# Three row tiles in flight in the attention stage of a hybrid decoder layer

## The chip, the cores and the metric

The kernel runs on one core of a Trainium2 chip. The metric is the device time of one execution in microseconds (us), lower is better; times are medians of several runs. A profile is one execution of its own, with its own time.

## What is computed

A decoder layer over 1,024 tokens and 16 prepended meta tokens, width 1024, all in float32 up to the experts. One input projection gives queries, keys and values of a sparse attention (8 heads of 64, 2 key/value heads), the queries, key and weights of its indexer (8 heads of 32), and the inputs of a gated recurrence and of merge gates. The part that the change touches, for one block of 128 query rows:

```python
rel = relu(einsum('bqhd,bkd->bqhk', iq, ik))           # 8 index heads
score = einsum('bqhk,bqh->bqk', rel, iw) * IDX_SCALE   # causal mask, then
_, sel = top_k(score, 256)                             # 256 keys per query
logits = q . k[sel] * scale                            # invalid ones -inf
o = softmax(logits) @ v[sel]                           # 8 heads
```

The layer goes on with the recurrence, the merge of both branches, and a mixture of 32 experts, four for each token.

## The kernel before

The core runs stages one after the other: project (the attention columns of the projection), attention, recurrence, merge, route, experts, combine. The change lies in stage_attention alone.

**Tiles.** The 1,040 rows are padded in front to nine row tiles of 128 (NT = 9, tile 0 holds the 16 meta rows). Tile i sees W[i] = 128 (i+1) − 112 keys: 144 for tile 1, 272, 400, 528, 656, 784, 912 and 1040 for tile 8. Attention runs for tiles 1 to 8. Each engine has a program of its own in order, and semaphores tie them.

**The work of a tile.** VectorE rotates its rows (rope, L558 to L566). GpSimd copies values (L520), the index key four times (L524) and query pairs (L526). TensorE turns queries (L713) and keys, index queries and index key (L717 to L720) through one PSUM bank, ps_t, which ScalarE empties (L641; L644 to L648) and which the turned probabilities (L750, copied at L671) use too. The dictionary number fixes the order in which that bank is used. Index scores: per index head a product on TensorE (L730), a relu on ScalarE (L655) and a weighted addition into score on VectorE (add_head, L577); rel has two buffers, score two (one for each tile parity). Selection (select): 32 rounds of MAX8 and MATCH_REPLACE8 (L586, L587) over W[i] columns mark the 256 largest scores, and L588 writes drop, 0 or −1e30; tile 1, with 144 keys, takes all (L594). Heads: per attention head logits (L740) into three banks of ps_l, mask and row maximum on VectorE (mask_logits, L602, L606), exponential on ScalarE (L661), turned probabilities (turn_probs, L750, groups of four key tiles; the second and third group wait for ScalarE to copy the group before), and attend (L762). After the eighth head VectorE divides by the sums (normalize, L611, L614), and SP stores the tile.

**The order before.** Two tiles are in flight. VectorE in iteration i: rope(i+1), the whole of select(i), then for each head h mask_logits(i, h) and add_head(i+1, h), then normalize(i). TensorE: turn_rows(i+1), which waits for rope and GpSimd's copies, then for each head index_product(i+1, h), logits(i, h), turn_probs(i, h−1), attend(i, h−1). So logits(i, 1) cannot start before mask_logits(i, 0), which follows select(i).

```python
for i in range(1, NT):          # VectorE, before
    if i + 1 < NT:
        rope(i + 1)
    select(i)
    for h in range(ATT_HEADS):
        mask_logits(i, h)
        if i + 1 < NT:
            add_head(i + 1, h)
    normalize(i)
```

**Fills.** The projection's other 4,096 columns are computed in this stage too, as 68 units (512 columns by a row tile) of eight matmuls each, 544 in all. On TensorE fill(i, h, place) (L776) issues a number of them at three places of each head: after the logits, after the turned probabilities, after attend. Each float32 matmul shows as two records. room holds the number for each place, by a hand-made rule: the first place of head 0 gets what should cover select(i) (22 in tile 2, 62 in tile 7, 91 in tile 8), and the rest goes evenly, one or two a place. A unit ends in a copy on ScalarE (take_units, L679) to one of three buffers, and GpSimd stores it (store_unit, L503) and loads the next weight chunk. Units alternate between the third banks of ps_x and ps_l; from first_a_only on (tile 7, whose index scores of tile 8 need the third bank of ps_x) they have one bank only, and from first_last on (tile 8) the first two of ps_x.

**Queues.** SP loads row tile i once keys and copies of tile i−2 are done (L477), then stores att of tile i−3 and 2.4 MB of zeros for a later stage (L485). GpSimd makes the copies of tile i when rope(i) is done, then issues the stores of the units that end in tile i−1 (ended).

## Time and profile before

| | us |
|---|---|
| median of 3 runs | 3144.55 |
| lowest, highest | 3142.1, 3147.8 |
| profiled execution | 3134.41 |
| its span | 3132.8 |
| attention stage in it, from the first transposes to the last attend | 174 to 1107 |
| TensorE busy, whole span | 2638.4 (84%) |
| VectorE busy, whole span | 1923.9 (61%) |
| ScalarE busy, whole span | 1437.3 (46%) |

Times in the trace are us from the span's start. PE is TensorE's matmuls, PEld its weight loads, DVE VectorE, ACT ScalarE, POOL GpSimd; L740 is line 740 of the kernel. A row of a group or wait reads "who, at which line <- whom it waited for: us in total, times, longest us". A windows row has the stretch, its length, then for PE, PEld, DVE, ACT and POOL the busy us and the number of instructions, and last the granted clock of TensorE (1.00 is 2.4 GHz, 0.50 is 1.2 GHz), the busy share of the DMA engines and GB/s. A timeline row has start, length, engine, line, operation, output<-input, shape and count of the merged instructions, and in brackets the idle time before it with what ended it. The digits of a slice row are busy tenths.

### The profile page before, as it was taken

Reading aid. Unit: us, or ns where it says so; the run is one execution under the profiler, and the core shown is the slowest. Engines: PE = TensorE matmul, PEld = TensorE weight load, DVE = VectorE, ACT = ScalarE, POOL = GpSimd, SP = SyncE. Lnnn points to the kernel's source line nnn. Section 1 sums busy time; section 2 is a strip of 40 time slices with the busy share of each in tenths; the row PEclk is TensorE's granted clock in tenths of the full one; section 3 lists DMA queues with packets and bytes.
Section 4 is the critical chain, followed back from the end, with each engine's and each line's share of the span. In section 5 each row is a group of like instructions: output and inputs, shape, how many; then the busy total and the mean of one; then the engine's idle time right before and its main releaser. Section 6 shows DMA issues by size and latency. Waiting matters only on the chain. (4 is left out here: it accounts for less than half of the span.)

```text
span 3132.8 us, 62408 instructions
## 1 busy us (share of the span) xinstructions
PE 2638.4 (84%) x25021; PEld 1998.1 (64%) x25021; DVE 1923.9 (61%) x2664; ACT 1437.3 (46%) x2044; POOL 286.3 (9%) x352
## 2 busy tenths in 40 slices
PE   7948888888889768778997089999999999999960
PEld 6824444445354434434444089999999999999960
DVE  3015674583929243531222468888888899999956
ACT  2012222213130232312222167788888898998951
POOL 0010000000000000000001511111110010000003
PEclk9969899999999955659998589999999999999985
DMA  5172232110110031122221469999999999999957
GB/s 186 53 236 62 86 93 56 47 54 17 54 41 37 14 114 33 50 83 97 81 81 64 166 228 324 329 324 331 345 350 350 355 374 404 400 402 401 403 190 285
DMA packets 172975, 595.13 MB, mean 190 GB/s; under 512 B 21472, under 2 KB 27368, under 8 KB 171816
## 3 DMA queue, kind: packets, MB, share of 16 engines
q1 hardware_dynamic: 140680, 488.03, 42.9%
q0 software_dynamic: 32160, 105.25, 9.6%
q8 instruction: 91, 1.49, 0.2%
q14 instruction: 44, 0.36, 0.0%
HBM read 510.51 MB, written 82.72 MB: 189 GB/s over the span
## 5 line engine op out<-in xcount | busy, mean ns | idle before, releaser
L1820 DVE SCALAR_TENSOR_TENSOR e_w<-e_raw,e_w 128x2048 f16<-128x2048 f32 x384 | 876.1, 2288 | 151.8 <-ACT e_w L1816 147.2
L1816 ACT ACTIVATE e_w<-e_raw 128x2048 f16<-128x2048 f32 x384 | 738.9, 1937 | 139.7 <-PE e_acc L1971 97.9
L1971 PE MATMUL e_acc<-e_xT,e_w 128*128 128x128 f16 (+2 forms) x12288 | 764.0, 224 | 5.6 <-DVE e_w L1820 2.0
L1971 PEld LDWEIGHTS e_acc<-e_xT,e_w 128*128 128x128 f16 x12288 | 754.0, 98 | 7.8 <-DVE e_w L1820 2.4
L1971 PE MATMUL e_acc<-e_a,e_w 128*128 128x128 f16 (+2 forms) x6144 | 385.6, 225 | 3.7 <-DVE e_a L2067 3.7
L1971 PEld LDWEIGHTS e_acc<-e_a,e_w 128*128 128x128 f16 x6144 | 376.8, 98 | 3.9 <-DVE e_w L1820 3.9
L776 PE MATMUL a_ps_x<-a_fw,xnT 128*128 128x512 f32 x560 | 259.0, 602 | 0.0
L776 PE MATMUL a_ps_l<-a_fw,xnT 128*128 128x512 f32 x528 | 249.6, 604 | 7.6 <-ACT a_fst L679 7.6
L602 DVE CUSTOM_DVE_ANT_0 a_lg<-a_ps_l,a_drop 128x144 f32<-128x144 f32 (+7 forms) x64 | 49.6, 775 | 305.6 <-PE a_ps_l L740 305.3
L586 DVE MAX8 a_top<-a_score 128x8 f32<-128x272 f32 (+6 forms) x224 | 189.1, 844 | 7.5
L587 DVE MATCH_REPLACE8 a_score<-a_top,a_score 128x272 f32<-128x272 f32 (+6 forms) x224 | 184.8, 825 | 0.0
L776 PEld LDWEIGHTS a_ps_x<-a_fw,xnT 128*128 128x128 f32 x560 | 103.6, 194 | 103.4 <-issue 102.3
L776 PEld LDWEIGHTS a_ps_l<-a_fw,xnT 128*128 128x128 f32 x528 | 96.7, 194 | 102.2 <-issue 98.3
L300 PE MATMUL p_acc<-p_w,xnT 128*128 128x266 f32 x576 | 130.5, 387 | 0.0
L300 PEld LDWEIGHTS p_acc<-p_w,xnT 128*128 128x128 f32 x576 | 108.5, 189 | 19.8
L1357 PE MATMUL m_ps_o<-w_out,m_mixT 128*128 128x512 f32 x256 | 111.9, 595 | 2.6 <-ACT m_mixT L1390 2.6
L671 ACT COPY a_pT<-a_ps_t 128x512 f32<-128x512 f32 (+3 forms) x112 | 55.4, 495 | 126.5 <-PE a_ps_t L750 126.2
L762 PEld LDWEIGHTS a_ps_o<-a_val,a_pT 128*128 128x128 f32 x704 | 88.2, 196 | 38.2 <-ACT a_pT L671 32.7
L503 POOL DMA_DIRECT2D scratch_proj<-a_fst x68 | 36.9, 542 | 785.0 <-ACT a_fst L679 777.3
L740 PE MATMUL a_ps_l<-a_keyT,a_qT 128*128 128x512 f32 (+4 forms) x224 | 86.6, 506 | 24.0 <-DVE a_mx L602 24.0
L730 PE MATMUL a_ps_x<-a_ikT,a_iqT 128*128 128x512 f32 (+4 forms) x224 | 88.9, 517 | 18.8 <-ACT a_ikT L648 14.1
L655 ACT ACTIVATE a_rel<-a_ps_x 128x144 f32<-128x144 f32 (+7 forms) x64 | 42.4, 663 | 133.5 <-PE a_ps_x L730 133.5
(276 smaller groups left out, 2860.1 us busy)
## 6 DMA issues: line engine op xcount, KB each, us to landing
e_raw<-in_w_gate SPq DMA_DIRECT2D x128, 1024.0 KB, 8.0
e_raw<-in_w_up SPq DMA_DIRECT2D x128, 1024.0 KB, 6.8
e_raw<-in_w_down SPq DMA_DIRECT2D x128, 1024.0 KB, 7.6
scratch_y<-a_start SPq DMA_DIRECT2D x8, 2400.0 KB, 16.8
scratch_proj<-a_fst POOLq DMA_DIRECT2D x68, 256.0 KB, 2.3
a_fw<-in_w_in POOLq DMA_DIRECT2D x8, 2048.0 KB, 8.7
m_gate<-scratch_proj SPq DMA_DIRECT2D x8, 1024.0 KB, 5.0
scratch_y<-e_yr POOLq DMA_DIRECT2D x16, 512.0 KB, 7.7
```

The source lines that it names most:

```text
L300: last = pe.matmul(acc[:, b, 0:CW], xnT[:, k, t * P:(t + 1) * P], w[:, u % 2, k, :], start=(k == 0), stop=(k == KT - 1))
L586: ch.link(dve.max(top8[:, :], s))
L587: ch.link(dve.match_replace(s, top8[:, :], s, TAKEN))
L671: act.copy(pT[:, n % 2, 4 * g:4 * g + k, :], ps_t[:, 0:k * P].rearrange("p (m t) -> p m t", m=k)).then_inc(s_te, 1)
L730: last = pe.matmul(ps_x[:, c // 512, 0:e - c], iqT[:, i % 2, h, :], ikT[:, FRONT + c:FRONT + e], start=True, stop=True)
L740: last = pe.matmul(ps_l[:, c // 512, 0:e - c], qT[:, i % 2, h, :], keyT[:, FRONT + c:FRONT + e], start=True, stop=True)
L762: last = pe.matmul(ps_o[:, h * HD:(h + 1) * HD], pT[:, n % 2, t, :], val[:, t, v:v + HD], start=(t == 0), stop=(t == i))
L776: last = pe.matmul(fill_bank(u), xnT[:, k, t * P:(t + 1) * P], fw[:, c % 2, k, :], start=(k == 0), stop=(k == KT - 1))
L1357: last = pe.matmul(ps_o[:, n, :], mixT[:, k, :], wo[:, k, n * 512:(n + 1) * 512], start=(k == 0), stop=(k == KT - 1))
L1816: act.activation(w[:, n % RING, 0, :, :], raw[:, n % RAW, :, :], ACT.Copy, scale=WS).then_inc(s_hi, 1)
L1820: dve.scalar_tensor_tensor(out=w[:, n % RING, 1, :, :].rearrange("p k f -> p (k f)"), in0=raw[:, n % RAW, :, :].rearrange("p k f -> p (k f ...
L1971: last = pe.matmul(bank[:, o:o + cap], w[:, n % RING, wp, k, f * P:(f + 1) * P], x[:, s * KPB + k, xp, 0:cap], start=first, stop=done)
```

## The change

Three tiles are in flight: heads of tile i, selection of tile i+1, index scores of tile i+2. VectorE's select is cut into eight chunks of four rounds, one after each head's mask_logits; add_head(i+2, h) follows it. The part that writes drop becomes mark(i+1) at the tile's end; normalize(i−1) follows the first mask of tile i, and rope(i+3) sits in the sixth head. Ahead of the loop stand the index scores of tiles 1 and 2. On TensorE turn_rows and on ScalarE take_rows are split into keys (with index queries) of tile i+2, then queries of tile i+1; they come after logits(i, 0). Tile 0's queries are no longer turned. SP stores att, and GpSimd stores the units, one tile later in their loops; GpSimd also waits for the queries' transposes of tile i−2 before it rewrites their buffer. The two bank changes of the fills come one tile earlier (tiles 6 and 7). room comes from a new rule: each head gets time in proportion to its other load, and a third of its fills at each of its places:

| fill matmuls in tile | 1 | 2 | 3 | 4 | 5 | 6 | 7 | 8 |
|---|---|---|---|---|---|---|---|---|
| before | 37 | 35 | 48 | 60 | 70 | 83 | 91 | 120 |
| of these in head 0 | 26 | 22 | 32 | 41 | 49 | 59 | 62 | 91 |
| after | 67 | 60 | 58 | 67 | 76 | 88 | 92 | 36 |
| of these in head 0 | 8 | 7 | 7 | 9 | 10 | 11 | 9 | 4 |

The diff, without its repetitive parts:

```diff
+        heads = [(i, h) for i in range(1, NT) for h in range(ATT_HEADS)]
+
+        def pace(i):
+
+            ahead = W[i + 1] if i + 1 < NT and W[i + 1] > K_SEL else 0
+            index = W[i + 2] if i + 2 < NT else 0
+            taken = W[i] + 400 + 2 * (ROUNDS // ATT_HEADS) * (ahead + 200 if ahead else 0) + (index + 200 if index else 0)
+            return max(taken, 7000), 1.7 * (index + W[i]) + 350 * (i + 1) + 600
+
+        def given(share):
+            return {(i, h): max(0.0, share * pace(i)[0] - pace(i)[1]) / FILL_NS for i, h in heads}
+
+        low, high = 0.0, 8.0
+        for _ in range(40):
+            share = (low + high) / 2
+            low, high = (share, high) if sum(given(share).values()) < UNITS * KT else (low, share)
+        done, owed = 0, 0.0
+        for key in heads:
+            owed += given(high)[key]
+            upto = min(UNITS * KT, round(owed))
+            for place in range(3):
+                room[(*key, place)] = (upto - done) * (place + 1) // 3 - (upto - done) * place // 3
             done = upto
-
-        odd = sum(n for (i, h, place), n in room.items() if i < NT - 1) % KT
-        room[NT - 2, ATT_HEADS - 1, 2] += KT - odd
-        room[NT - 1, 0, 0] -= KT - odd
+        room[NT - 1, ATT_HEADS - 1, 2] += UNITS * KT - done
...
+        first_a_only = min(ended(NT - 3))
+        first_last = min(ended(NT - 2))
...
+        for key in (("k", 0), ("k", 1), ("q", 1), ("k", 2)):
+            number[key] = len(number)
+        for i in range(1, NT):
+            if i + 2 < NT:
+                number["k", i + 2] = len(number)
             if i + 1 < NT:
                 number["q", i + 1] = len(number)
-                number["k", i + 1] = len(number)
-            if i >= 1:
-                for h in range(ATT_HEADS):
-                    for g in range(-(-(i + 1) // 4)):
-                        number["p", i, h, g] = len(number)
+            for h in range(ATT_HEADS):
+                for g in range(-(-(i + 1) // 4)):
+                    number["p", i, h, g] = len(number)
...
+                if i >= 3:
+                    pool.wait_ge(s_t, number["q", i - 2] + 1)
...
-                for u in ended(i - 1):
+                for u in ended(i - 2):
                     store_unit(u)
-            for u in ended(NT - 1):
+            for u in ended(NT - 2) + ended(NT - 1):
...
-            def select(i):
-
+            def select(i, h):
+
+                if i >= NT or W[i] <= K_SEL:
+                    return
                 s = score[:, i % 2, 0:W[i]]
-                dve.wait_ge(s_acc, IDX_HEADS * i)
+                if h == 0:
+                    dve.wait_ge(s_acc, IDX_HEADS * i)
+                for r in range(ROUNDS // ATT_HEADS):
+                    ch.link(dve.max(top8[:, :], s))
+                    ch.link(dve.match_replace(s, top8[:, :], s, TAKEN))
+
+            def mark(i):
...
             for h in range(IDX_HEADS):
                 add_head(1, h)
+                if h == 0:
+                    rope(2)
+            mark(1)
+            for h in range(IDX_HEADS):
+                add_head(2, h)
+                if h == 0:
+                    rope(3)
             for i in range(1, NT):
-                if i + 1 < NT:
-                    rope(i + 1)
-                select(i)
                 for h in range(ATT_HEADS):
                     mask_logits(i, h)
-                    if i + 1 < NT:
-                        add_head(i + 1, h)
-                normalize(i)
+                    if h == 0 and i > 1:
+                        normalize(i - 1)
+                    select(i + 1, h)
+                    if i + 2 < NT:
+                        add_head(i + 2, h)
+                    if h == 5 and i + 3 < NT:
+                        rope(i + 3)
+                mark(i + 1)
+            normalize(NT - 1)
...
-            take_rows(0)
-            take_rows(1)
+            take_keys(0)
+            take_keys(1)
+            take_queries(1)
             for h in range(IDX_HEADS):
                 relu(1, h)
+            take_keys(2)
+            for h in range(IDX_HEADS):
+                relu(2, h)
             for i in range(1, NT):
+                if i + 2 < NT:
+                    take_keys(i + 2)
                 if i + 1 < NT:
-                    take_rows(i + 1)
+                    take_queries(i + 1)
                 for h in range(ATT_HEADS):
-                    if i + 1 < NT:
-                        relu(i + 1, h)
-                    if h == 0:
-                        take_units(i, h, 0)
-                    else:
-                        take_units(i, h, 0)
+                    if i + 2 < NT:
+                        relu(i + 2, h)
+                    take_units(i, h, 0)
+                    if h:
                         take_probs(i, h - 1)
                     exponent(i, h)
...
-            turn_rows(0)
-            turn_rows(1)
+            turn_keys(0)
+            turn_keys(1)
+            turn_queries(1)
             for h in range(IDX_HEADS):
                 index_product(1, h)
+            turn_keys(2)
+            for h in range(IDX_HEADS):
+                index_product(2, h)
             for i in range(1, NT):
-                if i + 1 < NT:
-                    turn_rows(i + 1)
+                if i == NT - 3:
+                    pe.wait_ge(s_fe, first_a_only)
                 if i == NT - 2:
-                    pe.wait_ge(s_fe, first_a_only)
-                if i == NT - 1:
                     pe.wait_ge(s_fe, first_last)
                     pe.wait_ge(s_relu, IDX_HEADS * (NT - 1))
+                logits(i, 0)
+                if i + 2 < NT:
+                    turn_keys(i + 2)
+                if i + 1 < NT:
+                    turn_queries(i + 1)
                 for h in range(ATT_HEADS):
-                    if i + 1 < NT:
-                        index_product(i + 1, h)
-                    logits(i, h)
+                    if i + 2 < NT:
+                        index_product(i + 2, h)
+                    if h:
+                        logits(i, h)
                     fill(i, h, 0)
                     if h:
                         turn_probs(i, h - 1)
```

## Rows read from the trace of the kernel before

**Rows 1.** The page, TensorE's line of the 40 slices (78.3 us each)
```profile
PE   7948888888889768778997089999999999999960
```

**Rows 2.** Windows: tile 6's selection and head stretches, then all from 216 us
```profile
642.00:711.50 69.50, 60.56 (x138) 27.43 (x138) 67.25 (x111) 8.07 (x16) 5.90 (x12) 0.90 0.17 61
711.50:780.30 68.80, 61.28 (x268) 37.50 (x268) 17.92 (x33) 24.09 (x42) 1.62 (x3) 0.98 0.03 12
...
216.00:1107.00 891.00, 774.21 (x2620) 412.49 (x2619) 517.94 (x1021) 202.31 (x412) 49.56 (x98) 0.94 0.16 51
```

**Rows 3.** Waits of TensorE, 216 to 1107 us: total, times, longest
```profile
PE a_ps_t L750 <- ACT a_pT L671: 34.7, 48, 0.7
PE a_ps_t L713 <- issue: 24.6, 6, 4.1
PE a_ps_l L740 <- DVE a_mx L602: 24.0, 7, 6.6
PE a_ps_x L730 <- ACT a_ikT L648: 10.1, 5, 2.0
PE a_ps_t L717 <- ACT a_qT L641: 7.6, 6, 1.3
PE a_ps_l L776 <- ACT a_fst L679: 7.6, 9, 1.4
PE a_ps_o L762 <- ACT a_pT L671: 5.8, 11, 0.7
PE a_ps_x L730 <- issue: 2.1, 1, 2.1
```

**Rows 4.** Timeline: end of tile 5, then the end of tile 6's selection
```profile
645.74 1.09 PE L713 MATMUL a_ps_t<-ident,a_qpair 128*128 128x128 f32 x4 [4.10 <-issue]
...
648.09 0.48 PE L717 MATMUL a_ps_t<-ident,a_rows 128*128 128x128 f32 x1 [1.26 <-ACT a_qT L641]
...
712.58 2.98 PE L740 MATMUL a_ps_l<-a_keyT,a_qT 128*128 128x512 f32 x4 [3.01 <-DVE a_mx L602]
```

**Rows 5.** Timeline of TensorE over one head of tile 6, its first and last rows
```profile
721.27 1.69 PE L730 MATMUL a_ps_x<-a_ikT,a_iqT 128*128 128x512 f32 x4
...
729.06 1.94 PE L776 MATMUL a_ps_x<-a_fw,xnT 128*128 128x512 f32 x4
730.83 0.59 PE L730 MATMUL a_ps_x<-a_ikT,a_iqT 128*128 128x512 f32 x1
```

**Rows 6.** Timeline of TensorE: one unit of fill matmuls in tile 1
```profile
223.30 7.03 PE L776 MATMUL a_ps_x<-a_fw,xnT 128*128 128x512 f32 x16
```

**Rows 7.** Instructions of VectorE by shape: count, busy us, mean ns, idle before
```profile
L586 DVE MAX8 a_top<-a_score 128x8 f32<-128x1040 f32 x32 | 39.8, 1245 | 1.1
...
L586 DVE MAX8 a_top<-a_score 128x8 f32<-128x912 f32 x32 | 35.5, 1111 | 1.1
L587 DVE MATCH_REPLACE8 a_score<-a_top,a_score 128x912 f32<-128x912 f32 x32 | 34.9, 1092 | 0.0
...
L586 DVE MAX8 a_top<-a_score 128x8 f32<-128x272 f32 x32 | 14.2, 445 | 1.1
...
L577 DVE SCALAR_TENSOR_TENSOR a_score<-a_rel,a_iws,a_score 128x1040 f32<-128x1040 f32 x7 | 9.1, 1302 | 0.0
...
L602 DVE CUSTOM_DVE_ANT_0 a_lg<-a_ps_l,a_drop 128x784 f32<-128x784 f32 x8 | 7.8, 975 | 41.9 <-PE a_ps_l L740 41.8
```

**Rows 8.** Loads of row tiles (issue to landing), and the start of the stage
```profile
DMA to landing us min/median/max: 8.0/11.1/20.9
...
208.72 1.09 PE L713 MATMUL a_ps_t<-ident,a_qpair 128*128 128x128 f32 x4 [3.86 <-issue]
...
214.20 1.27 PE L730 MATMUL a_ps_x<-a_ikT,a_iqT 128*128 128x272 f32 x2 [2.01 <-ACT a_ikT L648]
...
215.51 0.40 ACT L655 ACTIVATE a_rel<-a_ps_x 128x272 f32<-128x272 f32 x1 [1.36 <-PE a_ps_x L730]
...
215.75 7.71 PE L776 MATMUL a_ps_l<-a_fw,xnT 128*128 128x512 f32 x16
```

More of the change, by code:

```diff
@@ L401, in stage_attention @@
         room, ends = {}, {}
-        for i in range(1, NT):
-            for h in range(ATT_HEADS):
-                for place in range(3):
-                    room[i, h, place] = 0
-            if W[i] > K_SEL:
-                lasts = ROUNDS * 2 * (W[i] / 0.96 + 200) - (11000 + 5 * W[i] if i < NT - 1 else 2000)
-                room[i, 0, 0] = int(lasts / (1000 if i == NT - 2 else 900))
-            else:
-                room[i, 0, 0] = 24
-        rest = UNITS * KT - sum(room.values())
-        assert rest >= 0
@@ L414, in stage_attention @@
-        heads = list(room)
-        weight = [W[i] + 400 for i, h, place in heads]
-        done = 0
-        for j, key in enumerate(heads):
-            upto = round(rest * sum(weight[:j + 1]) / sum(weight))
-            room[key] += upto - done
-            done = upto
-        odd = sum(n for (i, h, place), n in room.items() if i < NT - 1) % KT
-        room[NT - 2, ATT_HEADS - 1, 2] += KT - odd
-        room[NT - 1, 0, 0] -= KT - odd
+        heads = [(i, h) for i in range(1, NT) for h in range(ATT_HEADS)]
@@ L425, in stage_attention @@
+        odd = sum(n for (i, h, place), n in room.items() if i < NT - 2) % KT
+        room[NT - 3, ATT_HEADS - 1, 2] += KT - odd
+        room[NT - 2, 0, 0] -= KT - odd
+        for place, key in ((0, (NT - 2, 0, 0)), (1, (NT - 2, 0, 1)), (2, (NT - 2, 0, 2))):
+            short = max(0, -room[key])
+            room[key] += short
+            room[NT - 2, 0 if place < 2 else 1, place + 1 if place < 2 else 0] -= short
+        assert min(room.values()) >= 0
         made = 0
-        for key in heads:
+        for key in room:
@@ L477, in _ @@
                 sp.dma_start(rows[:, i % 2, :], scr["proj"][i * P:(i + 1) * P, 0:C_HQ]).then_inc(s_row[i % 2], 16)
-                if i >= 4:
-                    store(sp, i - 3)
+                if i >= 5:
+                    store(sp, i - 4)
                 if i < ZERO_DMAS:
@@ L486, in _ @@
                                  start[0:ZERO_P, 0:D].unsqueeze(1).to_broadcast([ZERO_P, ZERO_N, D])).then_inc(s_zs, 16)
-            for i in range(NT - 3, NT):
+            for i in range(NT - 4, NT):
                 store(sp, i)
```

25 lines of the change are left out of this document (14 added, 11 removed).

## The prediction

> **What bounds the kernel now.** The page comes first. In TensorE's line the slices of the attention stage (the third to the fourteenth, 157 to 1096 us) hold an 8 or a 9, but for a 4 at its start and a 7 at its end [rows 1]. That looks like a TensorE-bound stage with a little slack. The windows show where the slack lies: a tile alternates between a selection stretch (VectorE 67.25 of 69.50 us busy, TensorE 60.56, clock 0.90) and a head stretch (VectorE 17.92 of 68.80 us, TensorE 61.28, clock 0.98) [rows 2]. Over 216 to 1107 us, 891 us, TensorE is busy 774.2 us and VectorE 517.9 us at a mean clock of 0.94 [rows 2]. Neither engine is full in both kinds of stretch, and the two never trade work. The 116.8 us that TensorE idles are broken up by the list of its waits [rows 3].
>
> The timeline of one tile boundary names the stops [rows 4]. After the last attend of tile 5 come normalize and rope on VectorE and the copies on GpSimd, and only at 645.74, after 4.10 us idle, can TensorE turn the queries. It waits 1.26 us for ScalarE's copy of these, then again for that of the keys. At the other end of the selection the fills run out before VectorE is done, and the second head's logits, at 712.58, have waited 3.01 us for the mask of the first [rows 4].
>
> **TensorE must be the bound of each head for the change to pay, so that is checked first.** A head of tile 6 runs from 721.27 to 730.83, 9.56 us, and holds four fill matmuls (eight records, the last four shown) [rows 5]. Sixteen fill records take 7.03 us less a drain, 0.43 us each, so a fill matmul costs 0.86 us [rows 6]. The head's other work is 9.56 − 4 × 0.86 = 6.1 us. The new table gives tile 6 eleven fills a head: 6.1 + 0.2 (index scores of 1040 instead of 912 columns) + 11 × 0.86 = 15.8 us. On VectorE the same head gets four rounds of tile 7, each 1.111 + 1.092 us and 0.15 around them (a value load and a gap), 2.35, so 9.4; its mask, 0.975, with its maximum 1.3; and an addition of 1.302: 12.0 us [rows 7]. Tile 1 has about eight fills, 7.2 us, and 1.5 us of other work on TensorE, against four rounds over 272 columns, twice 0.445 and 0.15 each, 4.2, and 1.4 us on VectorE. Tile 7 has 11.5 fills and 5.2 us beside them (15.1 us) against four rounds over 1040 columns, twice 1.245 and 0.15 each, 10.6, and 1.5. TensorE is ahead by 3 us or more everywhere. A mask that stands behind selection rounds finds VectorE idle when its logits arrive, so its cover is this surplus; without it each head would cost VectorE's 12 us.
>
> **The change part by part, from 216 us on.**
> - Rope of tile i+3 moves into the sixth head of tile i, so the stop before the queries' transposes goes: 24.6 us in six [rows 3]. Its rows are loaded a tile ahead; the slowest such load took 20.9 us [rows 8], against a tile of over 70 us. Next latest are GpSimd's copies: they stand behind the unit stores of the tile before, and are done about 3 us after a tile's last fill where a unit ends there (the unit's copy, a store's issue and the copies themselves, and their handovers). TensorE has 3.5 us or more of transposes, attend and logits in between. I take 0; the other end is the whole stop, 4.1 us in six.
> - The selection no longer ends in a wait of logits: 24.0 us in seven [rows 3]. In its place stands the surplus above. Zero, at most 0.7 us a head (below).
> - The two halves of a tile's transposes change places. The pair of waits, 7.6 and 10.1 + 2.1 us, becomes one, of the keys' copy, 2.0 us a tile [rows 3]. The one of tile 1 falls in the start below, five stay: −19.8 + 10.2 = −9.6 us.
> - The clock. A clock of 0.94 over 891 us, with levels of 1.0 and 0.5 (2.4 and 1.2 GHz), is 0.06 × 2 × 891 = 107 us at the low level [rows 2]. The stops of the first and third item (44.4 us) lie mostly inside these, so some 62 us of work ran at half speed, which cost 31 us. A head stretch that begins after a stop of 3 us shows 0.98 over 68.8 us, about 3 us at the low level [rows 2, 4], which costs 1.7 us. The remaining stop of 2.0 us at five boundaries may do the same; I take all five, 8.5 us, with 0 as the other end. −31 + 8.5 = −22.5 us.
> - The start gets longer. Rope of tile 2 comes after the first addition of tile 1, waits there for its rows and shifts the index chain of tile 1 by 1.4 us. The first product of tile 2, now at 214.20 [rows 8], is then free of the stop for rope (3.86) and of the queries' turn and its copy (1.1 + 1.3): 214.2 − 6.3 + 1.4 = 209.3. Eight products in series over 272 columns at the low clock follow, 1.27 + a relu of 0.40 + 0.08, 1.75 each: 223.3. Logits of tile 1, two more groups of transposes with ScalarE's copy between them and the first product of tile 3: 5.6. The first fill comes at 228.9 and not 215.75 [rows 8], +13.1 us, of which 4.8 us (seven products of tile 2 at 0.46, four transposes, a product of tile 3, as they cost at the full clock) is work that the tiles no longer hold: +8.3 us.
> - Units of tile 6 now share one PSUM bank, as those of tile 7 do now, at 7.6 us in nine waits [rows 3]. Eleven units, each about 0.9 us: +2.4 us.
> - Kept: the wait of a head's second and third group of transposes for the copy of the first (34.7 us) and of attend (5.8) [rows 3]. The added wait of GpSimd for the queries' transposes has unit stores and later copies queued behind it; those transposes are a tile old by then, so nothing. SP's stores of att move one place back and find their data ready. The transposes and copies of tile 0's queries go, under the wait for tile 1's rows: nothing.
>
> Sum: −24.6 − 24.0 − 9.6 − 22.5 + 8.3 + 2.4 = −70.0 us. After the stage nothing changes. The profiled execution took 3134.4 us around a span of 3132.8; the median of the runs shown, 3144.55, is 10.1 us above it. So 3064.4 us profiled, and **3074.5 us** as a median. A difference of 0.2%, 6 us, is about what a measurement of this kernel can tell from none.
>
> The Trainium skill (Perfetto Trace Analysis, section "Identifying the Most-Contended Engine") would judge TensorE by the busy share of its weight loads and not of its matmuls. Here that is 412.5 of 891 us, 46%, below VectorE's 58%, which by that rule is the engine to free, with room for more than I forecast (rival D). The 0.43 us from fill record to fill record, without a gap over sixteen of them, speaks against it: this engine streams, and its weight loads hide behind that.
>
> **The rivals.**
> - *A, more than forecast.* The turn wait hides, no low stretch follows a boundary, unit copies are covered: another 10.2 + 8.5 + 2.4 + 3 = 24 us, 3050 us. For it: places between heads hold two to four fills instead of one, which covers attend's wait too. Against: nothing stands between the two turns. 0.15.
> - *B, a new wait in every head.* ScalarE serves in order: unit copy, copies of probabilities, exponential. A unit that ends just before a transpose, or a mask late behind selection rounds, delays each head by as much as a transpose group waits now, 0.7 us [rows 3]: 64 × 0.7 = 45 us, 3119 us. For it: more units end between heads. Against: only one unit ends per head. 0.12.
> - *C, the clock, on the slower side.* If the attends, transposes and short stops of each head now brought the low level as a stop at a boundary does, 1.7 us a head, 64 heads cost 109 us: +39 us, 3183 us; it decides from 42 heads on. Against it: head stretches of today mix the same pieces with fewer fills and run at 0.98 [rows 2]. 0.03. The Trainium skill (TensorE: Matmul & The Clock Gate, section "Why this matters for your kernels") asks for matmuls without idle gaps between bursts if the clock is to stay up; moving fills between heads trades long bursts for short ones.
> - *D, VectorE is the bound after all*, and what TensorE shows as busy is not. The body would shrink to about VectorE's 518 us plus the 41 us of kept waits, 560 of 891: some 2825 us. 0.01.
> - That the change does not do what it says would show as logits still waiting for a mask once a tile; the table leaves no head under 4 fills, and TensorE's surplus excludes it. No chance of its own.
>
> **How the numbers follow.** The forecast has 0.69. Its own range is 3060 (no low stretches, copies covered) to 3096 (the copies late by 4.1 us at five boundaries). The range given reaches down to just past A and up to 3098, leaving out B's upper part, C and D: 3048 to 3098. Faster: 0.69 + 0.15 + 0.12 + 0.01, less a hundredth for a B twice as dear, 0.96; same 0.01; slower 0.03.
>
> **What would show it.** Right: the windows of the stage show one even pattern, TensorE over 90% busy and VectorE 55 to 85% in each tile from 1 to 7; the wait of logits on the mask and of the query transposes on copies both under 3 us; the 34.7 us wait on probability copies within 5 us; first fill near 229; the stage's last attend 70 us earlier than now. Wrong: a line in which logits or the index product wait on VectorE or ScalarE some fifty times (B), a clock below 0.93 over the stage (C), or TensorE idle while VectorE is full (D).

## The result, and the profile after

The changed kernel took 3038.24 us as a median of 4 runs (3032.59 to 3043.45), the kernel before 3143.32 us (3128.1 to 3147.8). The ratio is 0.967, with a 95% interval of 0.964 to 0.971: 105 us less, where 70 were forecast. It is faster, as forecast, and 10 us below the lower end of the range.

The page of the changed kernel, with the busy line, TensorE's line and that of its clock over the 40 slices (75.9 us each; the attention stage is the third to the fourteenth):

```profile
PE 2601.3 (86%) x25017; PEld 1985.3 (65%) x25017; DVE 1922.2 (63%) x2664; ACT 1436.4 (47%) x2042; POOL 288.8 (10%) x352
...
PE   7939999999998677879993399999999999999960
...
PEclk9959999999999756589996699999999999999985
```

Where many 8s stood in the stage [rows 1] there are now nines, in the fourth to the thirteenth slice; the third has a 3 where a 4 stood, as the start has become longer. The windows over the same stage; after the busy times and instruction counts of TensorE, its weight loads, VectorE, ScalarE and GpSimd come the clock, the DMA share and GB/s:

```profile
225.60:1022.00 796.40, 740.19 (x2609) 400.00 (x2607) 510.53 (x1001) 201.34 (x407) 48.43 (x94) 0.99 0.17 54
225.60:302.70 77.10, 74.48 (x224) 37.73 (x223) 40.89 (x144) 19.38 (x49) 5.59 (x12) 0.95 0.13 44
676.70:814.80 138.10, 124.98 (x434) 65.87 (x433) 93.11 (x132) 33.49 (x59) 7.75 (x13) 1.00 0.12 44
814.80:936.60 121.80, 115.28 (x414) 62.38 (x413) 92.45 (x124) 25.15 (x45) 5.96 (x11) 1.00 0.10 37
936.60:1022.00 85.40, 73.72 (x330) 45.25 (x328) 12.04 (x27) 23.42 (x45) 2.70 (x5) 0.98 0.05 19
```

The lines are the whole body, then tiles 1, 6, 7 and 8. The two kinds of stretch of [rows 2] are gone: TensorE is at 90 to 97% in tiles 1, 6 and 7, VectorE at 53 to 76% (in tiles 2 to 5 at 92 to 97% and 67 to 78%), and the clock of the body rose from 0.94 to 0.99. The body, from the first mask to the end, took 796 us and not 891.

The waits of TensorE from 230 to 1022 us (total, times, longest), and below them those of VectorE, show why:

```profile
PE a_ps_t L796 <- ACT a_pT L708: 34.6, 48, 0.7
PE a_ps_t L753 <- ACT a_ikT L685: 10.5, 5, 2.1
PE a_ps_l L822 <- ACT a_fst L716: 4.6, 6, 0.8
PE a_ps_o L808 <- ACT a_pT L708: 4.3, 8, 0.7
```

```profile
DVE a_lg L627 <- PE a_ps_l L786: 207.5, 51, 9.6
DVE a_lg L627 <- issue: 43.5, 10, 9.7
```

That is TensorE's whole list. Of the lines of [rows 3] those of rope ("issue", 24.6 us) and of the mask (24.0 us) have no successor; the pair of turn waits is one, 10.5 us in five. In their place VectorE waits for logits in nearly every head, 251 us in all: idle time on the engine that does not set the pace. One head of tile 6 shows it, on VectorE:

```profile
695.43 0.97 DVE L627 CUSTOM_DVE_ANT_0 a_lg<-a_ps_l,a_drop 128x784 f32<-128x784 f32 x1 [6.11 <-PE a_ps_l L786]
...
705.91 1.30 DVE L593 SCALAR_TENSOR_TENSOR a_score<-a_rel,a_iws,a_score 128x1040 f32<-128x1040 f32 x1
711.55 0.97 DVE L627 CUSTOM_DVE_ANT_0 a_lg<-a_ps_l,a_drop 128x784 f32<-128x784 f32 x1 [4.34 <-PE a_ps_l L786]
```

Mask, four rounds (the omitted rows) and one addition take from 695.43 to 707.21, 11.8 us, against the 12.0 that the prediction worked out. Then VectorE waits 4.34 us for the next logits. The timeline of TensorE at the start of tile 6, to be read against [rows 4]:

```profile
676.42 0.27 PE L761 MATMUL a_ps_t<-ident,a_rows 128*128 128x128 f32 x1
...
679.12 0.63 PE L753 MATMUL a_ps_t<-ident,a_qpair 128*128 128x128 f32 x4 [2.10 <-ACT a_ikT L685]
679.58 2.01 PE L774 MATMUL a_ps_x<-a_ikT,a_iqT 128*128 128x512 f32 x6
681.44 7.11 PE L822 MATMUL a_ps_l<-a_fw,xnT 128*128 128x512 f32 x16
```

Three stops (4.10 and 1.26 us in [rows 4], and 2.0 us for the index key's copy) have become one of 2.10 us, between the two turns. The surplus is not the same everywhere. VectorE's idle time before a mask falls to 0.4 us in tile 3 (seventh head), and in tile 7, whose first two heads took 12.5 and 12.6 us, to almost nothing:

```profile
827.30 1.11 DVE L627 CUSTOM_DVE_ANT_0 a_lg<-a_ps_l,a_drop 128x912 f32<-128x912 f32 x1
...
839.92 1.11 DVE L627 CUSTOM_DVE_ANT_0 a_lg<-a_ps_l,a_drop 128x912 f32<-128x912 f32 x1 [0.98 <-DVE a_score L605]
```

**Where the time went, in one accounting.** From the first fill to the end of the last attend, each matmul record was counted at its time at the full clock (0.43 us for 512 columns, 0.11 for a transpose or an attend record); a record started at the low level was booked with as much again as "low clock", and the rest, start to start, is "gaps":

```
                     before   after   second profile of the changed kernel (e1)
first fill to end     891.1    791.5   794.9
work, full clock      714.9    710.6   710.6
low clock, extra       31.9      7.1    10.0
gaps                  144.3     73.8    74.3
```

The first fill came 41.7 us after the stage's first transpose before, and 54.8 us after it now. So the stage is 99.6 − 13.1 = **86.5 us** shorter. The page's span is 97.5 us shorter; 16.1 us of that stand in the next stage, the recurrence, whose code is the same:

```profile
1112.30:1404.20 291.90, 221.35 (x1261) 113.23 (x1261) 128.56 (x323) 78.16 (x190) 2.42 (x8) 0.56 0.21 70
```

```profile
1027.50:1303.30 275.80, 205.31 (x1261) 108.45 (x1261) 128.50 (x323) 78.10 (x190) 2.40 (x8) 0.61 0.23 74
```

The first line is the recurrence stage of the kernel before, the second that of the changed one. The instruction counts are equal, VectorE and ScalarE do the same, and TensorE's clock differs, 0.56 and 0.61. Whether the change causes that was the first question to the chip.

### The profile page after: what moved, and what is told of

It reads as the page before. It is cut to its first block and busy times, and to the rows that moved or that the text cites. A ratio compares the mean times of both kernels' runs of the same rounds, so it can differ in the third digit from the quotient of the medians.

```text
span 3035.3 us, 62425 instructions
## 1 busy us (share of the span) xinstructions
PE 2601.3 (86%) x25017; PEld 1985.3 (65%) x25017; DVE 1922.2 (63%) x2664; ACT 1436.4 (47%) x2042; POOL 288.8 (10%) x352
## 5 line engine op out<-in xcount | busy, mean ns | idle before, releaser
L822 PE MATMUL a_ps_x<-a_fw,xnT 128*128 128x512 f32 x576 | 269.7, 599 | 0.0
L822 PE MATMUL a_ps_l<-a_fw,xnT 128*128 128x512 f32 x512 | 239.1, 600 | 4.6 <-ACT a_fst L716 4.6
L302 PEld LDWEIGHTS p_acc<-p_w,xnT 128*128 128x128 f32 x576 | 109.6, 191 | 20.3
L1922 POOL DMA_INDIRECT e_xg<-scratch_xn,e_idx x48 | 90.9, 1893 | 177.9 <-DMA e_idx<-scratch_token 173.0
```

The source lines that it names most:

```text
L302: last = pe.matmul(acc[:, b, 0:CW], xnT[:, k, t * P:(t + 1) * P], w[:, u % 2, k, :], start=(k == 0), stop=(k == KT - 1))
L822: last = pe.matmul(fill_bank(u), xnT[:, k, t * P:(t + 1) * P], fw[:, c % 2, k, :], start=(k == 0), stop=(k == KT - 1))
L1922: pool.indirect_dma_start(out=xg[0:h, a_, :], out_offset=None, in_=scr["xn"], in_offset=bass.IndirectOffsetOnAxis(ap=idx[0:h, a_:a_ + 1], ...
```

## The experiments

### What belongs to the change: the same kernels again

**e1** is the changed kernel unedited, in a larger sample.

> The changed kernel once more, for a closer figure and a second profile. Theory 1 (the whole gain is made in the attention stage, by stops and low clock removed there): the stage, from its first transposes to the last normalize, takes again about 846 us against 933, and the recurrence stage, 276 us in the first profile of the changed kernel against 292 in the one of before, comes back to about 290, so that the ratio is near 0.972. Theory 2 (part of the gain, some 13 us, lies in the recurrence stage and belongs to the change): recurrence again near 276 us and a ratio near 0.967.

Measured: 3038.23 us (6 runs, 3026.18 to 3057.67) against 3128.43 (23 runs, 3117.61 to 3149.03), ratio 0.972 (0.968 to 0.976): 90 us less. The median of the changed kernel repeated to the hundredth, which is luck with single runs 31 us apart; the kernel before came out 15 us lower than in the first result. Neither theory came out whole: the ratio is the first one's, but the recurrence took 278.7 us in this profile, near the second one's 276 and not 290. One more profile of one kernel can't settle the recurrence, so each kernel was profiled twice more, all on one chip, unedited: **e12** and **e13** are the kernel before, **e14** and **e15** the changed one.

> The kernel of before, unchanged, for another profile. Theory 1 (the recurrence stage's time, 276 to 292 us so far at a clock of 0.61 to 0.56, varies from one execution to the next in any kernel): the attention stage within 3 us of 951, and the recurrence stage not always at 292. Theory 2 (the order of the attention stage decides it): 292 at 0.56 again.

> The kernel of before once more, as the last one. Theory 1: attention 951 within 3, recurrence anywhere from 276 to 292. Theory 2: 292 at 0.56.

> The changed kernel, unchanged, for another profile. Theory 1: attention within 3 us of 866, recurrence anywhere from 276 to 292. Theory 2: 276 to 279 at 0.60 again, as in both profiles so far.

> The changed kernel once more, as the last one. Theory 1: attention 866 within 3, recurrence anywhere from 276 to 292. Theory 2: 276 to 279 at 0.60.

Measured, in us: 

```
                      before  e12     e13     after   e1      e14     e15
attention stage        950.9   950.9   951.4   864.1   867.3   864.2   866.3
recurrence stage       291.9   278.6   285.2   275.8   278.7   278.6   278.6
whole execution       3134.4  3122.6  3128.2  3037.8  3036.7  3045.1  3032.2
```

(Attention stage: from its first instruction to the recurrence's first.) The recurrence of e12, the kernel before:

```profile
1112.30:1391.00 278.70, 208.08 (x1261) 110.81 (x1261) 128.59 (x323) 78.16 (x190) 2.42 (x8) 0.60 0.22 74
```

That is the changed kernel's figure, without the change. The recurrence scatters with its clock, in both kernels and in experiments of both kinds (278.5 in e4, 292.1 in e5). The attention stage hardly scatters, by 0.5 us before and 3.2 after: 951.1 on average before, 865.5 after. **The change is worth 85.6 us**, all of it in the attention stage as far as these profiles show; e12 to e15 agree over the whole execution (3125.4 − 3038.6 = 86.8; a third run of the kernel before on that chip, unprofiled, took 3135.94).

### Order and table, each alone

**e2** is the changed order with the fill table of before.

```diff
-            for place in range(3):
-                room[(*key, place)] = (upto - done) * (place + 1) // 3 - (upto - done) * place // 3
...
+            if W[i] > K_SEL:
+                lasts = ROUNDS * 2 * (W[i] / 0.96 + 200) - (11000 + 5 * W[i] if i < NT - 1 else 2000)
+                room[i, 0, 0] = int(lasts / (1000 if i == NT - 2 else 900))
```

> The changed order of the work, but the fills given out by the table of before (22 to 91 of them in head 0 of a tile, one or two at each other place). Theory 1 (the order pays only because each head's TensorE work is longer than its VectorE work): head 0 becomes TensorE's alone and the other seven VectorE's, tile 6 costs 51 + 6 us and 7 times 12 us, about 141 us, no less than the 138 us of before; over the stage some 870 us from the first mask on, about 3125 us in all (3105 to 3145). Rival (the order alone brings the gain, the table is a detail): within 15 us of 3038.

Measured: 3153.11 us, ratio 1.008 (1.005 to 1.010), 115 us above the changed kernel and 8 us above the range of the first theory. The body, then its waits, of TensorE and of VectorE:

```profile
225.80:1135.70 909.90, 790.75 (x2606) 419.75 (x2606) 505.98 (x995) 201.87 (x405) 48.27 (x94) 0.93 0.14 47
```

```profile
PE a_ps_l L781 <- DVE a_mx L622: 43.8, 23, 3.7
...
PE a_ps_l L817 <- ACT a_fst L711: 12.4, 8, 7.0
...
PE a_ps_t L791 <- ACT a_lg L693: 10.4, 6, 3.3
```

```profile
DVE a_lg L622 <- PE a_ps_l L781: 330.2, 14, 80.4
```

VectorE, with four rounds to do in each head, waits up to 80 us while TensorE works off the first head's long fill; in the seven short heads behind it TensorE waits for masks. The order alone gains nothing; 25 us are lost, 0.8%. The body is 111 us longer than e1's, where the theory had it at 870 us and not 909.9: by the accounting above some 73 us of gaps and 38 of low clock, which the theory did not book.

**e3** is the order of before with the even table.

```diff
-            if W[i] > K_SEL:
-                lasts = ROUNDS * 2 * (W[i] / 0.96 + 200) - (11000 + 5 * W[i] if i < NT - 1 else 2000)
...
+            owed += given(high)[key]
+            upto = min(UNITS * KT, round(owed))
+            for place in range(3):
+                room[(*key, place)] = (upto - done) * (place + 1) // 3 - (upto - done) * place // 3
```

> The order of before, two tiles in flight with the selection in one piece, but the fills spread by the table of the changed kernel. Theory 1: TensorE runs out of work during each selection, so most of the 411 us of selection stretches is idle time on it, and the heads get longer by the fills: about 200 us more than before, 3335 us (3300 to 3360). Rival (the even spread brings the gain by itself, by way of a steadier clock and fewer stops): at or below 3144.

Measured: 3393.25 us, ratio 1.084 (1.079 to 1.089), +265, where 200 were expected: 33 us above the upper end of the range of 3300 to 3360. Two waits of its TensorE:

```profile
PE a_ps_l L751 <- DVE a_mx L613: 238.4, 6, 84.7
PE a_ps_l L787 <- ACT a_fst L690: 57.2, 4, 54.9
```

With some ten fills in head 0 where up to 91 stood, TensorE has nothing to do during a selection: it waits for the mask in six of the seven, 16 to 85 us each, and in tile 7 54.9 us at a fill whose bank ScalarE has not emptied, since in its order that copy stands behind the exponential of the same head. These two make 293 us. Each half of the change is a loss without the other.

### A stop that was slack: rope alone

**e4** takes rope off the tile boundary in the order of before.

```diff
+            rope(2)
             for i in range(1, NT):
-                if i + 1 < NT:
-                    rope(i + 1)
                 select(i)
...
                         add_head(i + 1, h)
+                    if h == 5 and i + 2 < NT:
+                        rope(i + 2)
```

> The kernel of before with one edit: rope of tile i+2 in the sixth head of tile i, not at the start of tile i+1. Theory 1: the stop of TensorE before the queries' transposes goes (24.6 us in six) and with it part of the low clock behind it (some 8 of 31 us): 33 us less than before, 3111 us (3100 to 3122). Rival (GpSimd's copies stand behind the unit stores of the tile and TensorE waits for them all the same): less than 12 us gained, and the wait for the copies still 2 us or more at each tile.

Measured: 3125.17 us (10 runs), ratio 0.999 (0.996 to 1.002): no change. Neither theory holds. Its waits of TensorE, and the end of tile 6's selection:

```profile
PE a_ps_l L741 <- DVE a_mx L602: 42.9, 7, 8.0
PE a_ps_t L751 <- ACT a_pT L672: 34.6, 48, 0.7
...
PE a_ps_t L714 <- issue: 1.7, 2, 1.2
```

```profile
707.01 2.98 PE L741 MATMUL a_ps_l<-a_keyT,a_qT 128*128 128x512 f32 x4 [6.47 <-DVE a_mx L602]
```

The stop for rope went, 24.6 to 1.7 us, as the first theory had it, and no copy of GpSimd took its place. But the wait for the mask grew from 24.0 to 42.9 us, 3.01 to 6.47 at this boundary [rows 4]. In the old order a tile's first half was as long as VectorE's selection, so TensorE came to the mask earlier by what it had saved and waited there. Only 3.9 us were left in the stage. The 24.6 us are thus not a gain by themselves; they become one only when TensorE is the bound all through the tile.

### Who bounds: VectorE's work doubled

**e5** (changed) and **e6** (before) do every MAX8 twice, with the same values.

```diff
                     ch.link(dve.max(top8[:, :], s))
+                    ch.link(dve.max(top8[:, :], s))
                     ch.link(dve.match_replace(s, top8[:, :], s, TAKEN))
```

> The changed kernel with every MAX8 of the selection done twice (same values): 200 us more work on VectorE, spread over the heads of tiles 1 to 7. Theory 1 (TensorE bounds each head, VectorE has 3 us or more of surplus in it): VectorE's head becomes 7.5, 9.3, 11.1, 13.0, 14.9, 16.7 and 17.2 us in tiles 1 to 7 against TensorE's 9.6, 9.7, 10.1, 12.7, 14.3, 17.3 and 15.2; only what sticks out counts, 4 us a head in all, 32 us (20 to 45) over the changed kernel. Rival (the mask behind the selection rounds is on the path in each head): most of the 200 us.

> The kernel of before with every MAX8 done twice, the same 200 us on VectorE. Theory 1 (the length of a tile is set by the selection on VectorE, then by the heads on TensorE): nearly all of it is seen, 195 us more than before, 3323 us (3300 to 3335). Rival (TensorE is the bound in both stretches, as its busy share of 0.87 there may suggest): 100 us or less.

Measured: e5 3075.16 us, ratio 0.983 (0.981 to 0.985), 37 us above the changed kernel and in the range; e6 3341.41 us, ratio 1.069 (1.067 to 1.071), 214 us above the kernel before, where 195 were expected, and 6 us above the range. The bodies of e5 and e6:

```profile
225.80:1049.50 823.70, 756.06 (x2609) 406.96 (x2607) 697.32 (x1224) 201.74 (x407) 48.61 (x94) 0.97 0.16 52
```

```profile
217.80:1314.00 1096.20, 782.44 (x2620) 417.67 (x2618) 707.19 (x1245) 202.21 (x412) 49.56 (x98) 0.86 0.13 41
```

The same addition to VectorE, 187 and 189 us, costs the changed kernel's body 25 us (against 798.7 of e1) and the old one's 205. In the old order VectorE's selection is the path nearly one to one; in the new one seven eighths of it are covered. The bodies are the better measure than the medians here: the profiled execution of e5 is 48.9 us above e1's, and half of that stands in stages that this edit doesn't touch, 13.4 us of it in the recurrence (292.1 against 278.7).

### The remaining turn wait, and the order of the turns

**e11** turns the queries ahead of the keys, as the order of before did.

```diff
                 logits(i, 0)
+                if i + 1 < NT:
+                    turn_queries(i + 1)
                 if i + 2 < NT:
                     turn_keys(i + 2)
-                if i + 1 < NT:
-                    turn_queries(i + 1)
```

> The changed kernel with the queries of tile i+1 turned before the keys of tile i+2, as before the change. Theory 1 (each tile then waits twice, 1.3 us for the queries' copy and 2.0 for the keys', instead of once): 1.3 us and some 0.2 of drain more at six tiles, 9 us longer stage (7 to 11). Rival (the low clock after the longer stop counts too, as before the change): 15 us or more, with low-clock stretches at four or more boundaries.

Measured: 3050.27 us (2 runs), ratio 0.975 (0.971 to 0.979); the attention stage 880.7 us against e1's 867.3, 13.4 us more: above the first theory's 7 to 11 and below the rival's 15. The waits of TensorE:

```profile
PE a_ps_x L774 <- ACT a_ikT L685: 10.1, 5, 2.0
PE a_ps_t L761 <- ACT a_qT L676: 6.8, 5, 1.4
```

The second wait of a turn is back, 6.8 us. By the accounting above the body is 11.2 us longer: 6.8 us of gaps and 4.5 us of low clock. The other 2 us lie ahead of the body. Both theories had a part: a low stretch of 3.4 us now stands at each of the boundaries before tiles 3 to 6, and one of 6.8 at that before tile 2, as the rival had it. The exchange was worth the wait that the prediction gave it, 7.6 us in six [rows 3], and some clock.

### The place of a fill within its head

**e10** keeps each head's number of fills and puts all of them in place 0.

```diff
-                room[(*key, place)] = (upto - done) * (place + 1) // 3 - (upto - done) * place // 3
+                room[(*key, place)] = 0 if place else upto - done
```

> The changed kernel with each head's fills all in its first place, after the logits, instead of a third at each of three. Theory 1 (the thirds cover attend's wait for the copy of the last probabilities, as the stretch after each tile's last head shows at 0.7 us with nothing in between): 56 more such waits of 0.7 to 0.9 us, 45 us more than the changed kernel (35 to 55). Rival (only the number for each head counts, not its places): within 10 us of the changed kernel.

Measured: 3129.33 us (10 runs), ratio 1.001 (0.998 to 1.003), so +91, about twice what was expected. All that the change gains is gone. Body, waits and a part of one head, then e1's body:

```profile
225.30:1109.00 883.70, 795.89 (x2609) 425.64 (x2607) 511.83 (x1000) 201.78 (x407) 49.76 (x94) 0.94 0.15 49
```

```profile
PE a_ps_t L792 <- ACT a_pT L704: 34.7, 48, 0.7
PE a_ps_o L804 <- ACT a_pT L704: 34.4, 64, 0.7
```

```profile
884.97 0.66 PE L792 MATMUL a_ps_t<-ident,a_lg 128*128 128x128 f32 x4 [0.73 <-ACT a_pT L704]
886.30 2.40 PE L804 MATMUL a_ps_o<-a_val,a_pT 128*128 128x64 f32 x16 [0.68 <-ACT a_pT L704]
888.50 3.07 PE L782 MATMUL a_ps_l<-a_keyT,a_qT 128*128 128x512 f32 x4
```

```profile
224.30:1023.00 798.70, 742.37 (x2608) 401.07 (x2607) 510.68 (x1001) 201.57 (x407) 48.44 (x94) 0.99 0.16 54
```

The idle part came as expected: attend waits in 64 heads, and gaps grew by 43.9 us (118.2 against 74.3). The other half is the clock: 105.3 us of the body at the low level against 20.1, an extra of 51.4 against 10.0. The logits in the timeline are slow for it: 912 columns in 2.90 us, where 0.43 us a record of 512 columns make 1.53. This is the mechanism of rival C. In the changed kernel the low stretches stand at tile boundaries, at the start and in the last head; here they come within the heads, once a second stop of 0.7 us stands between transposes and attends of 64 columns: 17 of the 20 low stretches of this body begin in tiles 4 to 8, whose heads have both stops, and 16 of these behind the tile's first head. The Trainium skill (TensorE: Matmul & The Clock Gate, section "Why this matters for your kernels") warns of a clock that oscillates where thin matmuls wait for a DMA at every K tile; the trace shows the same kind of swing with waits of 0.73 us at most inside the heads, for ScalarE's copies.

### The waits that are left, filled

**e7** gives fills to the remaining waits: three between the two turns, one between groups of transposes, and the last head's transposes and attend of a tile get some too. ScalarE takes units at the same points.

```diff
+                    if g + 1 < -(-(i + 1) // 4):
+                        fill(i, h + 1, g + 1)
...
                     turn_keys(i + 2)
+                fill(i, 0, -1)
                 if i + 1 < NT:
                     turn_queries(i + 1)
...
                 turn_probs(i, ATT_HEADS - 1)
+                fill(i, ATT_HEADS, 3)
                 attend(i, ATT_HEADS - 1)
```

> The changed kernel with the same fills in other places: one between each two groups of a head's transposed probabilities (48 waits of 0.9 us), three between the turns of keys and queries of a tile, one before the last attend of a tile. Theory 1 (these waits, 44 + 10 + 5 us, are all on TensorE's path and the only stops left): 50 us less than the changed kernel (40 to 57). Rival (ScalarE is then late with its unit copies, or VectorE's 12 us a head become the bound): less than 25 us gained and a new wait on ScalarE or VectorE of 20 us or more.

Measured: 2978.40 us, ratio 0.951 (0.948 to 0.954), 60 us below the changed kernel, where 50 (40 to 57) were expected. The body, its waits, and the boundary before tile 6:

```profile
226.00:956.00 730.00, 724.16 (x2606) 389.66 (x2606) 510.39 (x999) 201.17 (x407) 48.44 (x94) 1.00 0.18 58
```

```profile
PE a_ps_l L847 <- ACT a_fst L737: 5.4, 7, 1.2
PE a_ps_o L833 <- ACT a_pT L728: 0.4, 1, 0.4
```

```profile
643.58 2.74 PE L847 MATMUL a_ps_l<-a_fw,xnT 128*128 128x512 f32 x6
646.16 0.60 PE L776 MATMUL a_ps_t<-ident,a_qpair 128*128 128x128 f32 x4
```

The body is at 724 of 730 us, 99% busy, with VectorE at 70%. That it is 68.7 us shorter than e1's, with no work removed, shows that the waits of 34.7, 10.5 and 4.3 us were on the path, and with them the ends of matmuls that stand as busy in front of each (gaps went from 74.3 to 16.9 us). Of the 68.7 us these are 57.4; some 8 are low clock that went with them, and 3 the first fill, which now follows the first mask at once. It settles rival D too: weight loads take 390 of 730 us, 53%, and the stream of matmuls at the full clock, some 711 us, nearly fills the body. The Trainium skill (Perfetto Trace Analysis, section "Identifying the Most-Contended Engine") judges TensorE by the share of peak arithmetic and by that of weight loads, of which the prediction set the second beside D. By it VectorE, at 70%, would still be the fuller engine; the trace disagrees.

**e8** works at the start instead: 24 fills between the index products of tiles 1 and 2, and the stores of zeros, which share the queue with the loads of rows, moved behind the first loads.

```diff
+START = (6, 1, 1, 1, 1, 1, 1, 1, 1, 2, 1, 1, 1, 1, 1, 1, 1, 1)
...
             for h in range(IDX_HEADS):
                 index_product(1, h)
+                fill(0, h, 0)
...
-                if i < ZERO_DMAS:
+                for z in {3: (0,), 4: (1,), 5: (2, 3), 6: (4, 5), 7: (6,), 8: (7,)}.get(i, ()):
```

> The changed kernel with another start of the stage: the stores of zeros begin after the loads of row tiles 0 to 3 instead of between them, and 24 fill matmuls stand in the waits of the first two index chains. Theory 1 (the 55 us from the first transposes to the first fill are a chain that leaves TensorE idle at the low clock, and 11 us of it are the rows of tile 1 behind 2.4 MB of zeros): 30 us less than the changed kernel (20 to 38), full clock from the index chain of tile 1 on. Rival (rows and weights share the DMA engines anyway, so the loads come no earlier, and fills only lengthen the chain): less than 10 us.

Measured: 3019.56 us, ratio 0.965 (0.964 to 0.967), −19 against e1, just less than the range. The rows of tile 1 landed at 172.4 us and not at 186.5, and the first index product came at 185.9 and not at 193.9, so the loads did come earlier, against the rival. The first mask came at 210.3 us instead of 224.3 with 24 fills done, and the attention stage was 24.8 us shorter; 6.6 us of that are missing in the whole for a longer recurrence (285.3 us). The body from the first mask on:

```profile
210.30:998.10 787.80, 725.68 (x2562) 393.18 (x2562) 510.97 (x999) 199.83 (x405) 48.84 (x96) 0.98 0.20 63
```

It holds 19 us less work than e1's and is only 10.9 us shorter. Part was given back: 5.5 us of gaps, 3.4 of them copies that came late at three boundaries, and 2.6 us of low clock. The two edits, the order of the stores and the fills at the start, were not run apart.

**e9** is e7 and e8 together.

> Both earlier edits together: fills in the waits between transposes, and the start with zeros stored later and 24 fills in the index chains. Theory 1 (both take idle time of TensorE off its own path, at different places, so they add up; the first gave 60 us, the second 19): 79 us less than the changed kernel, ratio to before 0.946 (0.941 to 0.951). Rival (with fewer fills left for the heads and no waits on TensorE, VectorE's 12 us a head or ScalarE become the bound): 60 us or less, with a wait on VectorE of 10 us or more.

Measured: 2952.31 us (6 runs, 2943.22 to 2958.67), ratio 0.944 (0.941 to 0.947), 86 us below the changed kernel where 79 were expected, and in the range given for the ratio. It beats the kernel before by 174 us, and is the best version of this study. Its body:

```profile
212.30:932.00 719.70, 707.34 (x2562) 381.45 (x2562) 511.10 (x999) 199.75 (x405) 49.69 (x96) 1.00 0.21 68
```

## Why the prediction was right and where it was wrong

The mechanism held. TensorE waited for VectorE in no head, the two large stops went, VectorE took its idle time in their place, and nothing that rivals B or C named came. The margin was overstated: "ahead by 3 us or more everywhere" was worked out for tiles 1, 6 and 7 alone, from an even share of fills, and VectorE's idle time before a mask was 0.4 to 2.2 us in six heads of tile 3 and nothing and 1.0 us behind the first two heads of tile 7. Of the signs that it named, TensorE's share, the wait on probability copies (34.6), the first fill (230.5, in a stage that began 1.6 us later) and the masks came as written; VectorE stands at 53% in tile 1, just under the 55 given, and the last attend came 84.9 us earlier, not 70. The size was wrong in two steps: the idle time in the sum for the stage, and the reference from which the sum was taken off.

**The sum for the stage was −70 and the stage gave −86.5 us** (85.6 over seven profiles). Term by term, from the profiled executions:

- Rope and the mask, −24.6 and −24.0: both lines are gone from the list. The turns, 19.8 to 10.2: it is 10.5. The kept wait of probability groups, 34.7: 34.6.
- The start, +13.1 less 4.8: first fill 13.1 us later within the stage, less 4.3 us of work, +8.8 where +8.3 stood.
- **The copies of units, mis-sized.** Eleven units end in tile 6, which took the single bank over from tile 7, and each was booked with a wait of 0.9 us, 10.0 where 7.6 had been. Six waits came, 0.77 us each, 4.6 in all: off by 5.4. By the table six of the eleven units end in the middle of a place, with the next fill right behind them, as in head 0:

```profile
681.44 7.11 PE L822 MATMUL a_ps_l<-a_fw,xnT 128*128 128x512 f32 x16
689.32 2.81 PE L822 MATMUL a_ps_l<-a_fw,xnT 128*128 128x512 f32 x6 [0.77 <-ACT a_fst L716]
```

  The other five end with their place, and the head's other work covers the copy.
- **Attend's wait, costed at nothing**, fell from 5.8 to 4.3 us: 1.5.
- The clock, −22.5: measured 7.1 − 31.9 = −24.8, in e1 −21.9. The total is right within its scatter, and partly by luck: 8.5 us were booked for low stretches at five boundaries, and of the 7.1 that came about 4 stand at two boundaries (before tiles 2 and 3), the rest at the start of the body and in its last head, where none was booked.
- **The idle time was read from the list of waits**, and that list is short. All idle time fell by 62.7 us (116.8 to 54.1), yet gaps counted start to start fell by 70.5. The end of a matmul before a stop is modelled and counts as busy. The stop before rope's transposes is 24.6 us by the list and 25.6 start to start, that before the mask 24.0 and 26.6 (of which 1.2 remain), the turns 19.8 and 22.5 (10.5 and 11.5 after). These make 1.0, 1.4 and 1.7, some 4 of the 7.8 us; the others lie spread over 2600 small steps and are not assigned.

Idle time 6.9, start −0.5, clock 2.3, ends and small steps 7.8: 16.5 us, which is the difference. The split of the last two is a matter of counting: where a record that outlasts a low stretch is booked as low for its measured length only, the clock's part is 0.2 and that of ends and small steps 9.9.

One head shows the same scale. Tile 7 was worked out at 15.1 us a head and took 121.8 / 8 = 15.2, an average of 12.5 to 20.3; tile 6 at 15.8 and took 17.3, 11.7 us more in the whole tile with the same 88 fills. It holds the turn wait (2.1) and all the unit waits (4.6), which the 15.8 left out; the other 5 us are not assigned.

**The reference was the second step that failed.** "After the stage nothing changes", and a median 10.1 us above the profiled execution, were both taken from three runs of before, of 3142 to 3148 us. 23 runs of it have a median of 3128.43. The profiled execution of the changed kernel also had the shorter recurrence, 275.8 against 291.9 us. Of the 36 us between forecast and median, 16.5 are the attention stage's, 11 come from the rest of the span (16.1 less 3.4 behind the recurrence and 1.6 ahead of the stage), and about 10 are the offset. The last two are taken for scatter and not for the change: e12 to e15 show that for the recurrence, and the part behind it took 1732.0 us in the first profile of the changed kernel and 1723.4 to 1737.5 in the three others, against 1728.4 to 1730.0 before. That the change moves these parts by nothing is not shown more closely than that. The range of 3048 to 3098 allowed for terms and not for this.

**What was argued of each part alone was partly wrong too.** The prediction books 24.6 us for rope and 24.0 for the mask, as if each were a gain. e4 shows that in the old order the first is slack of the second. Added up they are right only because order and table change together, which e2 and e3 show from the other side. Rival A's direction was the right one, by two of its items, the copies of units and the clock at boundaries (two or three low stretches at boundaries, where five were booked); its first, that the turn wait would be hidden, was wrong, since 2.1 us stand at each of five boundaries.

## What to carry to other kernels

Where two engines alternate as the bound, a stop on one can be slack against the other until the phases are mixed, as the stop for rope was: sum the stops only after checking that one engine is the bound in each step, and test it by adding to the other's work (187 us more gave +25 us of body here, 189 us in the old order +205). A new order and the table that feeds it are one change; test them together, and then place filler work at each wait inside a step, not merely in the step. Take the gain from the stage's own length over several profiles, for a stage behind it can scatter by 16 us, a third of the width of the range given here.

## What had not been expected of the hardware

- The clock fell within busy heads without a stop above 0.8 us in them: in e10, with two stops of 0.7 us a head (tiles 4 to 8) among transposes and attends of 64 columns, 105.3 of 880 us were at the low level; with one of the two filled (e1) 20.1 of 795, with both (e7) 2.7 of 730.
- A stage with the same 1261 matmul records took 276 to 292 us in different executions, with a mean clock of 0.61 to 0.56, and no edit here moved it one way.
- Weight loads of 53% went with a TensorE that was 99% busy and had 5.8 us of waits left in 730 (e7).
